# Six weight slots in the merge, token runs of 512+512+128, gated embeddings run by run, and another order for first loads and mixer steps

### Which function is being tuned?

```python
h = x + 0.5 * _swiglu(_rmsnorm(x, norm_ffn1), w_ffn1_gu, w_ffn1_down)
u = _rmsnorm(h, norm_mix)
z, xbc, dt_raw, v, gates = jnp.split(u @ w_in, cuts, axis=-1)
xbc = jax.nn.silu(causal_conv4(xbc))                 # 3 rows of past state
y, h_last = _ssd(xs, softplus(dt_raw + dt_bias), A, Bm, Cm, h0)   # chunks of 128
y = _rmsnorm((y + d_skip * xs) * jax.nn.silu(z), norm_ssd)        # in 8 groups
a_branch = y @ w_ssd_out
pooled, new_pool = _pool(v, pool0, pos0)             # windows 2, 4, 8, 16
b_branch = (einsum(pooled, w_pool_group) * pool_scale) @ w_pool_out
h = h + (g[0] * a_branch + g[1] * b_branch) @ w_o    # g = sigmoid(gates)
h = h + 0.5 * _swiglu(_rmsnorm(h, norm_ffn2), w_ffn2_gu, w_ffn2_down)
h = h + sigmoid(_rmsnorm(h, norm_ple) @ w_ple_gate) * (p @ w_ple)
y = _rmsnorm(h, norm_final)
```

### What was edited?

- Runs of block 1 are 512+512+128 tokens in place of 3x384. The third run is then just the sample tokens.
- In the merge `so` and `gab` of quarters 1 and 3 go to slots 4 and 5 once the last pooling matmul is done; the slots of the other slabs are named, and ffn2 begins at slot 4.
- The gated embeddings go run by run, with the 8 column tiles inside; norms of the next block's x and the final norms move to other places (`NEXT`).
- At the start `vec` is loaded first, the second run of x after the first has landed, the first gate and up slabs in four 128-column pieces each, ahead of GpSimd's constants; the other weights wait for the second run of x; waits for the constants and the sign of A move to the mixer.
- In the mixer's lists: the first part's dt comes ahead of the norm of the last run on TensorE and VectorE, `dt_two` behind the first projections on ScalarE, the second part's `dt_one` behind the first decays on VectorE; `to_tokens` ahead of `decay_w`, `square` ahead of the second `pre`; group norms ahead of the sample tokens' states, whose banks come from `k.dense`; the first diagonal matrices of the convolution earlier on GpSimd.
- Squares of a norm wait for their own column tile alone.

```diff
+NEXT = [(0, 7), (1, 4), (1, 7)]
...
-        w = 384 if s else 512
-        self.ts = [(lo, w) for lo in range(0, self.nt, w)]
+        self.ts = [(lo, min(512, self.nt - lo)) for lo in range(0, self.nt, 512)]
...
+    merge = {('so', 1): 4, ('gab', 1): 5, ('so', 2): ('so', 0), ('gab', 2): ('gab', 0), ('po', 1): ('pg',), ('so', 3): 4, ('gab', 3): 5,
+             ('o', 0): ('po', 0), ('o', 1): ('so', 0)}
...
+FIRST = [(0, ('gate', 1, 0)), (0, ('up', 1, 0))]
...
     # ffn, pe_program and dve_program
-                    if ct == 1 and t and m == 0:
+                    if ct == 1 and t and m == (0 if n == 512 else 3):
...
     # y_state, pe_program
-            pd = k.take(pe, ('dS', u, q, b), k.narrow)
+            pd = k.take(pe, ('dS', u, q, b), k.dense)
...
     # mixer, pe_program
         dt_sum(sb, sb.parts[0])
+        norm(sb, 'mix', last_t, k.narrow)
...
-            if i == 0:
-                norm(sb, 'mix', last_t, k.dense)
...
+            if u2:
+                group_norm(u2)
+            if s3:
+                group_norm(s3)
             if s1:
                 y_state(s1, 0)
             if s2:
                 y_state(s2, 2)
-            if u2:
-                group_norm(u2)
-            if s3:
-                group_norm(s3)
...
     # ple, pe_program, act_program and dve_program
-        for ct in range(2):
-            for t, (lo, n) in enumerate(sb.ts):
+        for t, (lo, n) in enumerate(sb.ts):
+            for ct in range(2):
...
     # mixer, act_program
         dt_one(sb, sb.parts[0])
-        dt_two(sb, sb.parts[0])
...
             if un:
                 pre(un, (0, 1))
+            if i == 0:
+                dt_two(sb, sb.parts[0])
             if s0:
                 pre(s0, (0, 1))
+            if u1:
+                to_tokens(u1)
+            if s1:
+                to_tokens_s(s1)
             if u1:
                 decay_w(u1)
...
-            if u1:
-                to_tokens(u1)
-            if s1:
-                to_tokens_s(s1)
+            if u2:
+                square(u2)
             if un:
                 pre(un, (2, 3))
...
     # mixer, dve_program
+        dt_one(sb, sb.parts[0])
         norm(sb, 'mix', len(sb.ts) - 1, k.h, k.xn)
-        dt_one(sb, sb.parts[0])
...
             if i == 0:
                 dt_two(sb, sb.parts[0])
-                dt_one(sb, sb.parts[1])
...
             if s1:
                 decay(s1)
+            if i == 1:
+                dt_one(sb, sb.parts[1])
...
     # load, pool_program
+        if n >= 4 and w[0] in ('so', 'gab'):
+            pool.wait_ge(mm_done, ('pg', s, 1, len(SBS[s].ts) - 1))
...
+    for q in range(4):
+        for i, c0 in enumerate((0, DFF)):
+            e.dma_start(out=k.wsl[i][:, :, q * 128:(q + 1) * 128], in_=k.dram['w_gu1'][:, c0 + q * 128:c0 + (q + 1) * 128].rearrange("(kc p) n -> p kc n", p=128)).then_inc(
+                k.w_first[2 * q + i].up('in'), 16)
...
-    pool.wait_ge(k.const_in, 'all')
-    pool.wait_ge(k.constb_in, 'all')
+    pool.wait_ge(k.xld[1], ('x', 0, 1))
...
+    e.dma_start(out=k.vec[:], in_=k.vec_d).then_inc(k.vec_in.up('vec'), 16)
     for t, (lo, n) in enumerate(SBS[0].ts):
+        if t:
+            sp.wait_ge(k.xld[0], ('x', 0, 0))
```

More of the change, by code:

```diff
@@ L102, in slot_plan @@
     at, holder, turn = {}, {}, 0
+    merge = {('so', 1): 4, ('gab', 1): 5, ('so', 2): ('so', 0), ('gab', 2): ('gab', 0), ('po', 1): ('pg',), ('so', 3): 4, ('gab', 3): 5,
+             ('o', 0): ('po', 0), ('o', 1): ('so', 0)}
     for s in range(2):
         for w in PLAN:
-            few = w[0] in ('xz', 'bc', 'v', 'pg', 'so', 'gab', 'po', 'o')
+            few = w[0] in ('xz', 'bc', 'v', 'pg', 'so', 'gab', 'po')
             slot = turn % 6
-            if few and slot >= 4:
-                turn += 6 - slot
-                slot = 0
+            if w in merge:
+                slot = merge[w] if isinstance(merge[w], int) else at[s, merge[w]][0]
+            else:
+                if few and slot >= 4:
+                    turn += 6 - slot
+                    slot = 0
+                if w == ('gate', 2, 0):
+                    turn, slot = 4, 4
+                turn += 1
             at[s, w] = (slot, holder.get(slot))
             holder[slot] = (s, w)
-            turn += 1
     return at
 SLOT = slot_plan()
+FIRST = [(0, ('gate', 1, 0)), (0, ('up', 1, 0))]
 class Count:
@@ L283, in __init__ @@
         self.dve_done = count("dve_done"); self.pool_done = count("pool_done")
-        self.const_in = count("const_in", 16); self.constb_in = count("constb_in", 16)
+        self.vec_in = count("vec_in", 16); self.const_in = count("const_in", 16); self.constb_in = count("constb_in", 16)
         self.wld = [count("wld%d" % i, 16) for i in range(6)]
+        self.w_first = [count("w_first%d" % i, 16) for i in range(8)]
         self.xld = [count("xld%d" % i, 16) for i in range(3)]
@@ L701, in ple @@
                     i.then_inc(mm_done.up(('ple', s, mi, t), ('used', s, ('ple',))), 1)
[L702 removed]
+                    if (t, mi) == (0, 1):
                         norm(sb, 'ple', len(sb.ts) - 1)
[L704 to L706 removed]
+                    if nxt and (t, mi) in NEXT:
+                        norm(nxt, 'ffn1', NEXT.index((t, mi)))
+                    if t and mi == 1:
                         norm(sb, 'final', t - 1)
[L709 to L710 removed]
     pe.wait_ge(dve_done, 'setup')
@@ L766, in ffn @@
         for t in range(len(sb.ts)):
-            norm(sb, after, t, k.h, lambda j: act.wait_ge(dve_done, ('hd', s, f, 4 + j % 4, t)))
+            norm(sb, after, t, k.h, lambda j: act.wait_ge(dve_done, ('hd', s, f, j, t)))
     def dt_one(sb, part):
@@ L946, in mixer @@
         units = sb.units
+        if sb.first:
+            act.wait_ge(k.const_in, 'all')
+            act.wait_ge(k.vec_in, 'vec')
+            e.activation(k.A96[:], k.s96[:, 1:2], AF.Exp).then_inc(act_done.up('A96'), 1)
         dt_one(sb, sb.parts[0])
-        dt_two(sb, sb.parts[0])
         for i in range(len(units) + 2 + sb.s):
@@ L1069, in ple @@
                     q += 1
-                    if nxt and (ct, t, m) in ((0, 0, 3), (0, 1, 1), (0, 1, 3)):
-                        tt = ((0, 0, 3), (0, 1, 1), (0, 1, 3)).index((ct, t, m))
+                    if nxt and (t, mi) in NEXT:
+                        tt = NEXT.index((t, mi))
                         norm(nxt, 'ffn1', tt, k.xst, lambda j: act.wait_ge(k.xst_in[tt], ('xst', tt)))
-                if ct == 1:
-                    norm(sb, 'final', t, k.h, lambda j: act.wait_ge(dve_done, ('hp', s, 4 + j % 4, t)))
+            norm(sb, 'final', t, k.h, lambda j: act.wait_ge(dve_done, ('hp', s, j, t)))
     ples = []
-    act.wait_ge(k.const_in, 'all')
     act.wait_ge(dve_done, 'setup')
-    e.activation(k.A96[:], k.s96[:, 1:2], AF.Exp).then_inc(act_done.up('A96'), 1)
     for t in range(2):
@@ L1345, in mixer @@
         units = sb.units
+        if sb.first:
+            dve.wait_ge(k.const_in, 'all')
+            dve.wait_ge(act_done, 'A96')
+            e.tensor_scalar(k.A96[:], k.A96[:], -1.0, None, ALU.mult).then_inc(dve_done.up('A96'), 1)
+            dve.wait_ge(dve_done, 'A96')
+        dt_one(sb, sb.parts[0])
         norm(sb, 'mix', len(sb.ts) - 1, k.h, k.xn)
-        dt_one(sb, sb.parts[0])
         for i in range(len(units) + 2 + sb.s):
@@ L1695, in pool_program @@
     e.memset(k.S[:], 0.0).then_inc(pool_done.up('S zero'), 1)
-    ffn_loads = lambda s, f: [load(s, w) for w in PLAN if w[0] in ('gate', 'up', 'down') and w[1] == f]
-    pool.wait_ge(k.const_in, 'all')
-    pool.wait_ge(k.constb_in, 'all')
+    ffn_loads = lambda s, f: [load(s, w) for w in PLAN if w[0] in ('gate', 'up', 'down') and w[1] == f and (s, w) not in FIRST]
+    pool.wait_ge(k.xld[1], ('x', 0, 1))
     for sb in SBS:
@@ L1701, in pool_program @@
         ffn_loads(s, 1)
+        if s == 0:
+            pool.wait_ge(k.vec_in, 'vec')
+            pool.wait_ge(k.const_in, 'all')
+            pool.wait_ge(k.constb_in, 'all')
         mixer(sb)
```

45 lines of the change are left out of this document (20 added, 25 removed).

### What does the profiler show before the change?

One profiled execution on the slowest core, in us unless ns is written; L12 is line 12 of the kernel. 1 busy time (PEld: TensorE's weight loads), 2 busy tenths in 40 slices (PEclk: granted clock), 3 DMA queues, 4 the chain that ended last, 5 costly groups with the idle time before them and its releaser, 6 DMA issues.

```text
span 2758.7 us, 37204 instructions; the slowest of 8 cores (2726.4 to 2758.7 us)
## 1 busy us (share of the span) xinstructions
PE 2321.3 (84%) x13042; PEld 1196.0 (43%) x13042; DVE 1159.5 (42%) x1980; ACT 987.5 (36%) x1727; POOL 586.4 (21%) x557
## 2 busy tenths in 40 slices
PE   4999688985787999988999677777775697999995
PEld 1444244442333444434666343444433354556652
DVE  2212566665521422153222467777765421332125
ACT  2111467785310211153111365666662311221124
POOL 1000244462100000000000155555543001000000
PEclk9999799997798999989999788888886798999998
DMA  9555223331635734458454214445425625534421
GB/s 161 77 74 79 39 24 35 35 47 25 115 52 77 107 62 69 77 115 189 64 85 84 60 42 95 101 107 107 111 85 124 143 31 77 92 48 66 73 39 69
DMA packets 235843, 217.98 MB, mean 79 GB/s; under 512 B 42032, under 2 KB 216592, under 8 KB 235536
## 3 DMA queue, kind: packets, MB, share of 16 engines
q0 software_dynamic: 196400, 131.39, 34.8%
q1 hardware_dynamic: 39264, 84.22, 9.3%
HBM read 306.81 MB, written 40.15 MB: 126 GB/s over the span
## 4 chain that ended last, share of the span: by engine, by line
PE 71%; DVE 11%; ACT 7%; DMA 5%; issue 4%; POOL 1%; SPq 1%; DVEq 0%; ACTq 0%; POOLq 0%
PE bank L329 70%; DMA sb_wsl<-w_in 4%; ACT sb_arena L861 2%; DVE sb_arena L1420 1%; DVE sb_arena L1286 1%; DVE sb_arena L1308 1%; DVE sb_xn L1126 1%; DVE sb_arena L1126 1%; ACT sb_arena L814 1%; ACT sb_arena L820 1%; DVE sb_arena L1312 1%; DMA sb_wsl<-w_gu 1%; ACT sb_arena L885 1%; DVE sb_arena L1481 1%; DVE sb_arena L1429 1%
## 5 line engine op out<-in xcount | busy, mean ns | idle before, releaser
L329 PE MATMUL bank<-sb_xn,sb_wsl 128*128 128x512 bf16 (+2 forms) x5280 | 1086.9, 362 | 115.1 <-DMA sb_wsl<-w_in 72.3
L329 PEld LDWEIGHTS bank<-sb_xn,sb_wsl 128*128 128x128 bf16 x5280 | 516.3, 101 | 631.2 <-issue 211.9
L329 PE MATMUL bank<-sb_arena,sb_wsl 128*128 128x384 bf16 (+1 forms) x2640 | 537.0, 357 | 54.1 <-DVE sb_arena L1429 18.9
L329 PE MATMUL bank<-sb_arena 128*128 128x512 bf16 (+5 forms) x2888 | 432.6, 297 | 128.8 <-ACT sb_arena L814 37.6
L329 PEld LDWEIGHTS bank<-sb_arena,sb_wsl 128*128 128x128 bf16 x2640 | 263.3, 100 | 301.5 <-issue 86.8
L329 PEld LDWEIGHTS bank<-sb_arena 128*128 128x128 bf16 (+1 forms) x2888 | 231.2, 99 | 311.8 <-issue 167.4
L1136 DVE TENSOR_TENSOR sb_arena<-bank,sb_arena 128x384 bf16<-128x384 f32 (+1 forms) x220 | 133.9, 611 | 478.2 <-PE bank L329 477.3
L764 ACT ACTIVATE sb_arena<-bank 128x384 f32<-128x384 f32 (+1 forms) x220 | 116.9, 533 | 503.8 <-PE bank L329 488.7
L743 ACT ACTIVATE sb_arena<-sb_arena 128x384 bf16<-128x384 f32 (+1 forms) x200 | 98.9, 555 | 359.5 <-DVE sb_arena L1146 281.7
L329 PE MATMUL bank<-sb_xn,sb_arena 128*128 128x384 bf16 (+1 forms) x1120 | 219.9, 348 | 0.0
L329 PE MATMUL bank<-sb_arena,sb_one 128*128 128x512 bf16 (+2 forms) x280 | 87.7, 407 | 119.5 <-ACT sb_arena L743 52.0
(11 more groups left out here) (145 smaller groups left out, 2084.7 us busy)
## 6 DMA issues: line engine op xcount, KB each, us to landing
sb_wsl<-w_gu POOLq DMA_DIRECT2D x28, 1024.0 KB, 16.8
sb_wsl<-w_in POOLq DMA_DIRECT2D x48, 512.0 KB, 7.9
sb_arena<-ssm SPq DMA_DIRECT2D x32, 512.0 KB, 3.9
o_ssm_s<-sb_arena SPq DMA_DIRECT2D x32, 512.0 KB, 3.1
sb_arena<-w_gu POOLq DMA_DIRECT2D x12, 1024.0 KB, 22.2
sb_wsl<-w_d POOLq DMA_DIRECT2D x12, 1024.0 KB, 11.9
sb_arena<-xT SPq DMA_DIRECT2D x6, 1536.0 KB, 17.4
sb_wsl<-w_in POOLq DMA_DIRECT2D x32, 256.0 KB, 11.2
```

The lines of the kernel that those rows point to most:

```text
L329: return e.matmul(out, l, r, start=start, stop=stop)
```

### How fast was the old version?

| | |
|---|---|
| median of 3 runs | 2767.45 us (2758.59 to 2846.28) |
| the profiled execution | 2760.2 us; its slowest core spans 2758.7 us, the others 2726.4 to 2755.1 us |
| busy share of the span | TensorE 84%, VectorE 42%, ScalarE 36%, GpSimd 21% |
| mean granted TensorE clock, slowest core | 0.915 |
| chain that ended last | TensorE 71%, VectorE 11%, ScalarE 7%, DMA 5%, issue 4% |
| moved by DMA | 217.98 MB, 79 GB/s mean |

### What happened to the run time?

Run time went down by 6.4%.

| | before | after |
|---|---|---|
| median | 2781.38 us of 4 runs (2758.59 to 2846.28) | 2595.15 us of 4 (2590.28 to 2600.9) |
| the profiled execution | 2760.2 us, core 1 spans 2758.7 | 2600.9 us, core 5 spans 2599.3 |
| busy share of TensorE, its mean clock | 84%, 0.915 | 88%, 0.945 |

The ratio is 0.9357, with a 95% interval of 0.9272 to 0.9442. The forecast was 2572 us in 2525 to 2635. It held as a total, but only the terms for the merge and the runs held by themselves; start, mixers and gated embeddings gave less than I counted. So it is worth taking apart.

A forecast was written before the change was run, and what follows sets the result against it. FFNs were filled by TensorE; the change could win only idle time and low clock, chiefly in the mixers. Terms -14 - 38 - 10 - 52 - 55 - 24 - 2 = -195 us gave 2565, plus 7 for the median: 2572 us, range 2525 to 2635.

The forecast's parts named there:

- start: Kernel start: x's second run lands at about 28.5 us, so TensorE's stream begins earlier; -14 us (-6 to -20).
- first mixer steps: Start of both mixers: reordering shortens TensorE's waits, 20 us in block 0 and 18 in block 1; -38 (-22 to -48).
- steady, mixer 0: Block 0's 14 like steps: copies first remove TensorE's wait for `weigh`, about 1 us each; -10 us (-3 to -20).
- steady, mixer 1: Block 1's 16 steps: earlier copies move VectorE's chain up, net 3 to 4 us a step; -52 us (-15 to -80).
- merge: Merges: slots 4 and 5 remove 45.1 us of waits for `gab`, clock recovery gives 10; -55 us (-45 to -62).
- gated embeddings: Gated embeddings run by run: 12 us less behind block 0 and 12 at the kernel's end; -24 us (-5 to -35).
- runs: Block 1's 512+512+128 runs: 128-column matmuls take 0.055 us each, so the exchange costs nothing.
- (1): Mixer 1: dense ring takes back `to_tokens`' gain, 15 us won in place of 52; 2609 us, chance 0.16.
- (2): Both mixers: with the waits gone the clock stays at 2.4 GHz, more gained than counted; 2540 us, chance 0.12.
- (3): Merge: slabs and h compete, so it waits as before despite the new slots; 2617 us, chance 0.06.
- (4): Block 1's 128-column matmuls take 0.080 us each, so the runs cost 41 us; 2613 us, chance 0.08.
- (5): 128-column matmuls don't overlap in long streams, 0.222 us each, costing 272 us; 2844 us, slower, chance 0.02.

The follow-up runs named there:

- u_dt: Changed kernel with the old order of the first mixer steps put back on TensorE, ScalarE and VectorE; 2610.69 us, ratio 0.948.
- c_dt: Changed kernel with mixer slabs and v loaded early, and the old order of the first mixer steps put back; 2562.68 us, ratio 0.9301.
- u_tokens: Changed kernel with ScalarE's old step order back: copies of x and B behind the decays' exponentials, squares later; 2630.5 us, ratio 0.9541.
- c_tokens: Changed kernel with mixer slabs and v loaded early, and ScalarE's old order of a step put back; ratio 0.9421, profiled execution 2593.7 us.
- u_narrow: Changed kernel with the banks of the sample tokens' states taken from the narrow ring of four again; 2609.07 us, ratio 0.9451.
- u_slots: Changed kernel with the weight slots dealt out as before, four for the merge; 2650.69 us, ratio 0.9614.
- u_ple: Changed kernel with the gated embeddings by column half again and their norms in the old places; 2610.71 us, ratio 0.9469.
- u_runs: Changed kernel with three runs of 384 columns in block 1 again; 2587.44 us, ratio 0.9385.
- m_xz_early: Changed kernel with the next group's two mixer slabs issued in a group's first step, not its second; 2565.3 us, ratio 0.9302.
- b_xz_early: Kernel before the change with the next group's mixer slabs issued in the first step of a group; ratio 0.9981.
- m_best: Changed kernel with mixer slabs and v loaded early, runs of 384, and x's second run not waiting for the first; 2531.34 us, ratio 0.9188.
- m_both_early: Changed kernel with the mixer slabs issued a step earlier and v's slabs in the last group's first step; 2540.88 us, ratio 0.9214.

### Why the prediction came out as it did

The sum's own frame is profiled execution against profiled execution: -195 us were forecast, -159 came (2758.7 to 2599.3; -162 as means). That is 36 us short. The median missed its 2572 by 23 only, and the rest is luck: 7 us had been added for the spread of the runs before, and the changed kernel's median happens to lie 6 below its profiled execution. By its terms:

| term | forecast | measured, and from which run (what undoing it cost, where a u_ or c_ run is named) |
|---|---|---|
| start | -14 | -8.2 (stage before the first dt sum) |
| first mixer steps | -20 and -18 | 13.3 and 7.8 (u_dt); 16.3 and 6.8 without late slabs (c_dt) |
| steady, mixer 0 | -10 | 7.3 (u_tokens); 17.8 without late slabs (c_tokens) |
| steady, mixer 1 | -52 | 29.6 + 10.8 = 40.4 (u_tokens, u_narrow); 37.7 + 10.8 = 48.5 with c_tokens |
| merge | -55 | 60.8 (u_slots) |
| gated embeddings | -24 | 14.3 (u_ple) |
| runs | 0 | +4 (u_runs) |

The squares by their own column tile (-2) were not tried by themselves. With the start as measured, the parts undone singly on the changed kernel come to 148 us of the 162. For the steady steps c_tokens shows that a part of their worth was hidden in the slack ahead of the late slabs; the rest of the difference is not shown.

**Right.** The merge, mechanism and size: the wait for `gab` went and the low clock with it, 137.30 us busy of 137.30 at 0.99 against 138.78 of 162 at 0.91. The price of 128 columns, 0.055 against 0.056 us. The mechanism in the steady steps of mixer 1: VectorE stood 4.42 and 5.75 us ahead of `weigh` and stands 2.75 and 0.54 now, 6.03 and 4.07 in u_tokens; over the mixer it is 81.1, 24.4 and 74.0 us: the copies are the cause. Without the late slabs the term measures 48.5 of its 52 us, with the banks' 10.8, which had been counted as a cost. In mixer 0 the step went from 20.6 to 19.7 us, as the 1.0 a step had it, though I misread the row: the 1.65 us of the earlier trace rows end with the copy L814 at 600.19 us, just behind `weigh` at 600.05. With the copies first, TensorE waits for the squares (L908) in their place, and for less; a steady step of m_xz_early:

```profile
570.29 0.90 PE L338 MATMUL bank<-sb_arena,sb_one 128*128 128x512 bf16 x2 [0.90 <-ACT sb_arena L908]
```

**The step that failed** is in the steady steps: "less about half where the next weights land just in time". I had seen that the weights were close, and priced it at half of 14 us, 7, in block 0 and at nothing in block 1. It cost 20. The two mixers gave 78 us of the 100 forecast, and 98 with the slabs early (m_xz_early): of the 22 that were missing, 13 are this step's, and the others come from the first steps, below. A slab issued at the end of a step and read 12.9 us later doesn't come earlier when the steps get shorter; what is won in front of it is waited for. Its landing did not get shorter: the mixer's loads of 512 KB took a median of 8.0 us on the slowest core before and 8.3 on the slowest after. m_xz_early gave 20 us back as a mean and 30 in the metric. That the bound is in the main new is shown by b_xz_early, where the same edit gave 4.4 us as a mean and no change in the metric. What should have warned me: the kernel before already had waits for these slabs in mixer 0, 6.4 us in 3 times on core 1, and differences of 20 us between its cores there (392.8 to 412.8), which the early slabs halve.

**Mis-sized: the start.** "Run 0 shares the engines with the pieces and lands at about 15 us", run 1 at 28.5. They landed at 19.4 and 37.4. Rate and volume were right together: without the wait run 1 is there by 27.2 us (m_best). What I missed is that the wait puts the queue's own issue in series: SyncE's 16 issues of x take until 26.1 us, and run 1 is there 11 us after the last. TensorE's stream did start at 28.17 us, as forecast from about 29, but with a granted clock of 0.53 from 31 to 36 us (this core; 0.56 to 1.00 on the others) and a norm that had to wait:

```profile
28.83 7.52 PE L338 MATMUL bank<-sb_xn,sb_wsl 128*128 128x512 bf16 x15 [0.29 <-DVE sb_xn L1139]
38.13 4.22 PE L338 MATMUL bank<-sb_arena,sb_one 128*128 128x512 bf16 x8 [1.79 <-ACT sb_arena L754]
```

An early start of a stream that then waits is worth less than the shift of its first instruction: 15 us earlier, 8 won. The Trainium skill ("DMA: Bandwidth & Descriptors", Specifications) puts the least transfer for line rate at 512 bytes; the pieces write rows of 256. The eight pieces took a median of 19.8 us to land, x's transfers of the same 256 KB 9.6. But they differ in the queue and in the cast to bf16 too, so no run here shows what the short rows cost by themselves. The pieces TensorE needed first were there when run 0's norm was done: its first matmul waited for VectorE.

**Mis-sized: the first steps**, 20 for 13 to 16 in block 0 and 18 for 7 to 8 in block 1. For block 1 I carried block 0's working over and took the longer norm as a gain; the new order's own waits there (10.5 us above) were not laid out.

**Mis-sized: the gated embeddings' end**, 12 for 1 to 4. I counted the last tiles and forgot the norms: run by run, each final norm stands whole between tiles. VectorE's and TensorE's timeline near the end:

```profile
2581.44 5.38 DVE L1139 SCALAR_TENSOR_TENSOR sb_arena<-sb_arena,sb_vec 128x512 f32<-128x512 f32 x8
```

```profile
2587.17 0.37 PE L338 MATMUL bank<-sb_arena 128*128 128x128 bf16 x2 [3.34 <-DVE sb_arena L1500]
```

A norm of the 512 columns ahead (5.38 us) sits inside the last run of 128, whose own tiles need 0.29 us each, and TensorE waits 3.34 us behind it. The short last run has nothing to hide it with.

**The rivals.** (1) fell: undoing the ring made mixer 1 longer. (2) fell in the changed kernel, and its time of 2540, which m_both_early reached (2540.88), was reached another way: there the clock of mixer 1 is 0.90, as in the changed kernel, and not 1.00, and what went are waits for slabs. (3) fell, the merge has no wait. (4) and (5) fell by the 0.056 us and by u_runs.

**The signs.** No wait at a mixer's start is over 8 us (the longest is 7.0), TensorE waits 35.6 us for `sample_states`, below the 40 that would have been wrong, and block 1's mixer has its clock above 0.86 but takes 527 us in place of 500. One sign of being wrong did show: ffn1 of block 1 was to stay at 257 us and takes 264.2. The runs aren't the cause, as with runs of 384 (u_runs, its slowest core) it takes 264.7 from its first matmul; before, the 257 began 9 us behind that matmul (1266.72 to 1525.42 are 258.7). The norms moved to its start are the likely cause, which is not shown.

### What carries over to other kernels?

When steps get shorter, go through every load that is issued inside them: the time from issue to first use shrinks with the step, the landing time didn't here, so a load that was in time becomes the bound. Issue it as soon as its slot is free, not where it was still early enough. And compare the cores before you sum up: a spread that lies in one stage points to a wait on transfers there, and the metric pays the worst core's.

### What did the runs show of the hardware that was not expected?

Two things. The wait for the same slabs at the same place differs from core to core: 5.3 to 19.9 us in one execution of the changed kernel, whose mixer 0 took 367.6 to 392.1 us and whose spans differ by 34; the slabs' loads of 512 KB took a median of 6.5 us to land on core 2 and 8.3 on core 5. With the loads early the same stage took 353.8 to 356.9. Why the cores differ is not shown. And holding x's second half back until the first had landed did not bring the first earlier: 19.4 us with the wait, 17.6 without (16.9 to 19.4 and 15.9 to 17.6 over the cores), so the second half took nothing from the first that this run shows.
